# One tensor per block of tokens for x and the output, block-wise start, and a last norm in wide steps

**Profile.** One profiled execution on the slowest core, in us unless ns is written; L12 is line 12 of the kernel. 1 busy time (PEld: TensorE's weight loads), 2 busy tenths in 40 slices (PEclk: granted clock), 3 DMA queues, 4 the chain that ended last, 5 costly groups with the idle time before them and its releaser, 6 DMA issues.

```text
span 5330.9 us, 86441 instructions; the slowest of 8 cores (5268.6 to 5330.9 us)
## 1 busy us (share of the span) xinstructions
PE 5016.8 (94%) x34613; PEld 3348.4 (63%) x34630; DVE 1909.2 (36%) x3832; ACT 981.3 (18%) x2104; POOL 225.1 (4%) x429
## 2 busy tenths in 40 slices
PE   3999999998999999999999999999999999999990
PEld 2666666676655666666666666666666566666660
DVE  4322222342535333333532222335444533333351
ACT  2201010155234000001410101013003510000020
POOL 0000000000000000000000000000000000000000
PEclk8999999998988999999999999999999999999995
DMA  6777687443424364554477768654544344343449
GB/s 122 128 109 131 104 129 110 79 79 55 71 74 78 59 90 72 74 86 62 69 115 108 134 99 135 105 84 67 80 75 89 63 78 89 57 92 70 78 37 49
DMA packets 86121, 464.58 MB, mean 87 GB/s; under 512 B 8544, under 2 KB 27232, under 8 KB 43744
## 3 DMA queue, kind: packets, MB, share of 16 engines
q0 software_dynamic: 61200, 402.71, 48.8%
q1 hardware_dynamic: 24528, 56.34, 6.1%
HBM read 836.53 MB, written 25.18 MB: 162 GB/s over the span
## 4 chain that ended last, share of the span: by engine, by line
PE 93%; DVE 2%; SPq 1%; issue 1%; ACT 1%; DMA 1%; DVEq 0%; ACTq 0%
PE ps L296 93%; SPq L76 1%; ACT L302 1%; DVE t_sb L305 0%; DVE r_sb L372 0%; DMA xT_sb<-xT 0%; DMA pool_sb<-mdr 0%; PE ps L775 0%; DVE xT_sb L308 0%; ACT pool_sb L302 0%; ACT sq_sb L302 0%; ACT r_sb L302 0%; DVE pool_sb L305 0%; DVE acc_sb L305 0%; DVE t_sb L316 0%
## 5 line engine op out<-in xcount | busy, mean ns | idle before, releaser
L296 PE MATMUL ps<-h_sb,pool_sb 128*128 128x384 bf16 (+1 forms) x19968 | 2936.2, 309 | 49.9 <-DVE h_sb L312 49.9
L296 PEld LDWEIGHTS ps<-h_sb,pool_sb 128*128 128x128 bf16 x19968 | 1933.4, 97 | 1037.9 <-issue 68.5
L296 PE MATMUL ps<-pool_sb 128*128 128x384 bf16 (+2 forms) x11920 | 1707.5, 305 | 54.9 <-issue 29.2
L296 PEld LDWEIGHTS ps<-pool_sb 128*128 128x128 bf16 x11920 | 1153.7, 97 | 600.6 <-issue 59.4
L305 DVE TENSOR_TENSOR t_sb<-ps,r_sb 128x384 f32<-128x384 f32 (+1 forms) x1152 | 589.3, 513 | 1750.1 <-PE ps L296 1748.5
L302 ACT ACTIVATE t_sb<-t_sb 128x384 f32<-128x384 f32 (+1 forms) x576 | 280.4, 488 | 2654.8 <-DVE t_sb L305 2654.6
L308 DVE SCALAR_TENSOR_TENSOR xT_sb<-ps,xT_sb 128x384 f32<-128x384 f32 (+1 forms) x768 | 394.6, 514 | 770.9 <-PE ps L296 766.8
L305 DVE TENSOR_TENSOR pool_sb<-t_sb 128x384 bf16<-128x384 f32 (+1 forms) x576 | 296.7, 515 | 85.3 <-ACT t_sb L302 22.6
L76 POOL DMA_DIRECT2D pool_sb<-w x304 | 160.6, 529 | 3732.8 <-PE ps L296 3415.3
L296 PE MATMUL ps<-pool_sb,h_sb 128*128 128x256 bf16 (+1 forms) x1728 | 272.0, 321 | 21.4 <-DMA pool_sb<-mdr 13.3
L302 ACT ACTIVATE h_sb<-xT_sb,gains_sb 128x384 bf16<-128x384 f32 (+1 forms) x336 | 194.9, 580 | 283.9 <-DVE xT_sb L305 169.6
(11 more groups left out here) (67 smaller groups left out, 718.8 us busy)
## 6 DMA issues: line engine op xcount, KB each, us to landing
pool_sb<-w POOLq DMA_DIRECT2D x176, 1024.0 KB, 10.7
pool_sb<-w POOLq DMA_DIRECT2D x128, 704.0 KB, 7.6
pool_sb<-wk POOLq DMA_DIRECT2D x16, 1024.0 KB, 13.4
pool_sb<-wqT POOLq DMA_DIRECT2D x16, 1024.0 KB, 14.8
pool_sb<-wv POOLq DMA_DIRECT2D x16, 1024.0 KB, 13.5
pool_sb<-wo POOLq DMA_DIRECT2D x16, 1024.0 KB, 13.9
pool_sb<-conv_cv POOLq DMA_DIRECT2D x16, 1024.0 KB, 13.7
mdr<-pool_sb SPq DMA_DIRECT2D x8, 1024.0 KB, 15.0
```

The costliest lines, as they stand in the source:

```text
L296: return lambda e: e.matmul(o, l, r, start=start, stop=stop)
```

**Starting point.**

- time, median of 3 runs: 5319.11 us (5304.18 to 5322.03)
- profiled execution, its own time: 5332.64 us
- span of its slowest core (core 4): 5330.9 us
- spans of the 8 cores: 5268.6 to 5330.9 us
- TensorE matmul busy: 5016.8 us (94%)
- VectorE, ScalarE, GpSimd busy: 1909.2 (36%), 981.3 (18%), 225.1 us (4%)
- hardware DMA queue (x, output, memory matrices): 24528 packets, 56.34 MB, 6.1% of 16 engines' span
- chain that ended last: TensorE 93%, VectorE 2%, SyncE's queue 1%, DMA 1%

**Reference program.**

```python
# x: (1, 8192, 2048) f32, mem: (1, 256, 2048) f32, two layers, d_ff 5632
def swiglu(h, w13, w2):
    gate, up = jnp.split(h @ w13, 2, axis=-1)
    return (jax.nn.silu(gate) * up) @ w2

for i in range(2):
    x = x + 0.5 * swiglu(rmsnorm(x, ffn1_norm[i]), ffn1_w13[i], ffn1_w2[i])
    h = rmsnorm(x, mix_norm[i])
    x = x + (gmlp_mixer(h, ...) if i % 2 == 0 else short_conv_mixer(h, ...))
    x = x + mem_cross_attn(rmsnorm(x, xattn_norm[i]), rmsnorm(mem, mem_norm[i]), ...)
    x = x + 0.5 * swiglu(rmsnorm(x, ffn2_norm[i]), ffn2_w13[i], ffn2_w2[i])
return rmsnorm(x, final_norm)      # y = x * rsqrt(mean(x*x) + 1e-6) * gain
```

**Modification.** x and the output become three DRAM tensors each, one per block, laid out as SBUF holds them: for a partition, four chunks of one block are one run of 6144 bytes (4128 for the third block) instead of four rows of 1536 (1032) bytes at a pitch of 4104 bytes. x in SBUF is three tensors as well. At the start the copies of a block, half of them on ScalarE, stand directly before that block's first matmuls and statistics; one weight piece is loaded, and the others wait for the third quarter of the second block of x. Only that first piece is used block by block. In the last stage ScalarE multiplies x by the last gain in a step of its own after the square, and VectorE multiplies four chunks at a time by the inverse RMS, in four steps for each block, one after each of the columns 2 to 5 of the next block.

```diff
@@ -152,7 +152,7 @@
     def din(name, shape):
         return nc.dram_tensor(name, list(shape), F32, kind="ExternalInput").ap()
 
-    xT_d = din("xT", [D, NT]).rearrange("(c p) t -> p c t", p=128)
+    x_d = [din(f"x_{b}", [128, KC * n]).rearrange("p (c t) -> p c t", c=KC) for b, (_, n) in enumerate(BL)]
     memT_d = din("memT", [D, MEM]).rearrange("(c p) t -> p c t", p=128)
     gains_d = din("gains", [128, 11 * 16])
     ident_d = din("ident", [128, 128])
@@ -175,14 +175,15 @@
     wk_d = [din(f"wk_{l}", [8, 128, 4096]) for l in range(2)]
     wv_d = [din(f"wv_{l}", [8, 128, 4096]) for l in range(2)]
     wo_d = [din(f"wo_{l}", [8, 128, 4096]) for l in range(2)]
-    out_d = nc.dram_tensor("outT", [D, NT], F32, kind="ExternalOutput").ap().rearrange("(c p) t -> p c t", p=128)
+    out_d = [nc.dram_tensor(f"out_{b}", [128, KC * n], F32, kind="ExternalOutput").ap().rearrange("p (c t) -> p c t", c=KC)
+             for b, (_, n) in enumerate(BL)]
     mdr = [nc.dram_tensor(f"mdr_{l}", [4, 128, 4096], BF16, kind="Internal").ap() for l in range(2)]
     vdr = [nc.dram_tensor(f"vdr_{l}", [4, 128, 4096], BF16, kind="Internal").ap() for l in range(2)]
 
     def sb(name, shape, dt):
         return es.enter_context(nc.sbuf_tensor(name, list(shape), dt))
 
-    X = sb("xT_sb", [128, KC, NT], F32)
+    X = [sb(f"x{b}_sb", [128, KC, n], F32) for b, (_, n) in enumerate(BL)]
     H = sb("h_sb", [128, KC, NT], BF16)
     P = sb("pool_sb", [128, POOLB // 2], BF16)
     R = sb("r_sb", [128, NT], F32)
@@ -316,13 +317,14 @@
         return lambda e: e.tensor_copy(out=out, in_=in_)
 
 
+    x_tok = {}
     g_sem = sem("s_gains")
     dma(SP, gains[:, :, :].rearrange("p a b -> p (a b)"), gains_d, g_sem, writes=[("gains",)])
     for b, (t0, n) in enumerate(BL):
         for k in range(4):
             xs = sem(f"s_x{b}_{k}")
-            dma(SP, X[:, 4 * k:4 * k + 4, t0:t0 + n], xT_d[:, 4 * k:4 * k + 4, t0:t0 + n], xs,
-                writes=[("x", c, b) for c in range(4 * k, 4 * k + 4)])
+            x_tok[(b, k)] = dma(SP, X[b][:, 4 * k:4 * k + 4, :], x_d[b][:, 4 * k:4 * k + 4, :], xs,
+                                writes=[("x", c, b) for c in range(4 * k, 4 * k + 4)])
     c_sem = [sem(f"s_c{i}") for i in range(3)]
     dma(SP, cw[:, :, :].rearrange("p a b -> p (a b)"), cw_d, c_sem[0], writes=[("cw",)])
     dma(SP, lngb[:, :, :].rearrange("p a b -> p (a b)"), lngb_d, c_sem[1], writes=[("lngb",)])
@@ -349,7 +351,7 @@
 
     def post(d, b, gi, on=None):
         t0, n = BL[b]
-        xs = X[:, d, t0:t0 + n]
+        xs = X[b][:, d, :]
         if gi is not None:
             h, g = H[:, d, t0:t0 + n], gains[:, gi, d:d + 1]
             fn = ts(h, xs, g, None, ALU.mult) if on is DVE else act_fn(h, xs, AF.Copy, scale=g)
@@ -506,7 +508,7 @@
                     reads=[(stg, dh, d2) for dh in range(2) for d2 in range(4)], writes=[("dr", l, side, h)])
 
 
-    def ffn(l, f, nxt, lead=1, side=None, last=False):
+    def ffn(l, f, nxt, first=False, side=None, last=False):
         hid = TR.alloc(0, GS * NT * 2)
         HID = pv(0, BF16, [GS, NT])
 
@@ -527,14 +529,17 @@
         for g in range(NG):
             j0 = 0
             if g == 0:
-                ws = [load(w13_d[(l, f)][j], 4096, 256) for j in range(lead)]
+                wk, W = load(w13_d[(l, f)][0], 4096, 256)
+                if first:
+                    POOL.wait([x_tok[(1, 2)]])
                 for b in range(NB):
-                    for j, (wk, W) in enumerate(ws):
-                        gb, ub = unit(j, W, wk, b)
-                        if j == 0:
-                            stats([b])
-                        finish(j, b, gb, ub)
-                j0 = lead
+                    if first:
+                        for d in range(KC):
+                            post(d, b, 0, on=DVE if d % 2 else ACT)
+                    gb, ub = unit(0, W, wk, b)
+                    stats([b])
+                    finish(0, b, gb, ub)
+                j0 = 1
             for jl in range(j0, GS):
                 wk, W = load(w13_d[(l, f)][g * GS + jl], 4096, 256)
                 gbs = [proj(W, wk, 0, b) for b in range(NB)]
@@ -567,12 +572,13 @@
                         wk, W2 = ws[d // 2]
                         down(W2, wk, d % 2, d, b)
                         post(d, b, None)
+                        job(ACT, [act_fn(X[b][:, d, :], X[b][:, d, :], AF.Copy, scale=gains[:, 10, d:d + 1])],
+                            reads=[("x", d, b), ("gains",)], writes=[("x", d, b)])
                         if d == 1 and b > 0:
                             stats([b - 1])
                             todo = final_steps(b - 1)
-                        if d > 1:
-                            for _ in range(-(-len(todo) // (KC - d))):
-                                todo.pop(0)()
+                        elif d > 1 and todo:
+                            todo.pop(0)()
                 stats([NB - 1])
                 for fn in final_steps(NB - 1):
                     fn()
@@ -591,17 +597,17 @@
     o_sem = sem("s_out")
 
     def final_steps(b):
+
         t0, n = BL[b]
 
-        def step(c):
-            xs = X[:, c, t0:t0 + n]
-            job(DVE, [stt(xs, xs, gains[:, 10, c:c + 1], R[:, t0:t0 + n], ALU.mult, ALU.mult)],
-                reads=[("x", c, b), ("r", b), ("gains",)], writes=[("x", c, b)])
-            if c % 4 == 3:
-                dma(SP, out_d[:, c - 3:c + 1, t0:t0 + n], X[:, c - 3:c + 1, t0:t0 + n], o_sem,
-                    reads=[("x", i, b) for i in range(c - 3, c + 1)])
-
-        return [(lambda c=c: step(c)) for c in range(KC)]
+        def step(k):
+            cs = slice(4 * k, 4 * k + 4)
+            xk = [("x", c, b) for c in range(4 * k, 4 * k + 4)]
+            job(DVE, [tt(X[b][:, cs, :], X[b][:, cs, :], R[:, t0:t0 + n].unsqueeze(1).to_broadcast([128, 4, n]), ALU.mult)],
+                reads=xk + [("r", b)], writes=xk)
+            dma(SP, out_d[b][:, cs, :], X[b][:, cs, :], o_sem, reads=xk)
+
+        return [(lambda k=k: step(k)) for k in range(4)]
 
     def gmlp(nxt):
         CHB = [min(ch // 3, 2) for ch in range(9)]
@@ -838,13 +844,9 @@
                  lambda b: [(gr, fc, b) for fc in range(KC)], nxt)
 
 
-    for b in range(NB):
-        for d in range(KC):
-            post(d, b, 0, on=DVE)
-        flush_pend()
     set_ring([0, 1, 2, 3, 4, 5])
+    ffn(0, 0, 1, first=True, side=memory_side(0, 3, 6, 7))
     dma(POOL, ident[:, :], ident_d, c_sem[2], writes=[("ident",)])
-    ffn(0, 0, 1, lead=3, side=memory_side(0, 3, 6, 7))
     set_ring([4, 5, 6, 7])
     gmlp(2)
     xattn(0, 4)
```

More of the change, by code:

```diff
@@ L950, in _prep @@
         m = dict(shared)
-        m["xT"] = np.ascontiguousarray(xs.T)
+        xT = xs.T.reshape(16, 128, NT).transpose(1, 0, 2)
+        for b, (t0, n) in enumerate(BL):
+            m[f"x_{b}"] = np.ascontiguousarray(xT[:, :, t0:t0 + n]).reshape(128, KC * n)
         in_maps.append(m)
@@ L964 @@
     res = run_bass_kernel_spmd(nc, in_maps, core_ids=list(range(NCORES)))
-    outs = [np.asarray(r["outT"]).T for r in res.results]
+    outs = []
+    for r in res.results:
+        parts = [np.asarray(r[f"out_{b}"]).reshape(128, KC, n).transpose(2, 1, 0).reshape(n, D) for b, (_, n) in enumerate(BL)]
+        outs.append(np.concatenate(parts, axis=0))
     outs = [outs[0]] + [o[2:] for o in outs[1:]]
```

**After the run.** The kernel now needs 2.6% less time.

The changed kernel takes 5174.6 us (median of 4 runs: 5173.61, 5174.06, 5175.15 and 5354.02 us) beside 5315.67 us for the kernel before on the same chip: ratio 0.9736, 95% interval 0.9714 to 0.9759. That is 141 us less. The forecast was 5185 us with 5155 to 5230 us as its range. Some executions, like the one of 5354.02 us, ran with the cores of one die at a lower granted clock; the ratios leave them out, and where the profiled execution of an experiment was one of them, only cores of its other die are read.

The account below looks back on a forecast made before the run. The transfers of x and of the output were taken as the limit at the two ends, TensorE in the middle; gains of 36 + 31 + 4 + 64 = 135 us took 5319 to about 5185 us, range 5155 to 5230 us.

Parts of the forecast that it names:

- The stores at the end: Tail, after the last norm: 89 us of output stores become 25 us at 100 GB/s, gain 64 us.
- floor of 70 GB/s: Tail: lowest rate expected for the new output stores, from a 1 MB store landing in 15.0 us; 100 to 150 likely.
- The stall inside the last matmuls: Tail: TensorE's 29.2 us stall amid the stores and the half clock of 15 matmuls behind it go, about 31 us.
- The start: Head: x and one weight load take 59 us at 160 GB/s; gain about 36 us.
- the first unit of matmuls: Head: TensorE's first unit is through all blocks near 63 us instead of 99 us.
- The order of the work: Head: each block's copies, matmuls and statistics follow its own arrival, five weight loads wait; gain about 36 us.
- The last norm: Tail: the norm ending 12.4 us after the last matmuls saves some 4 us through four wide steps.

**Why the prediction was right, and right in part by luck.**

The main cause: the rows of x and of the output lay at a pitch of 4104 bytes, each starting 8 bytes further off a 64-byte boundary of memory than the last, and the stores of the output crawled, at 48 GB/s on average over the last 141 us with the DMA engines busy for 91% of that time. The change put the runs on such boundaries as a side effect of its layout (the third block's runs of 4128 bytes at least on 32-byte ones). The old kernel with nothing but 14 tokens of padding in x and the output, a pitch of 4160 bytes, took 5174.2 to 5177.8 us on a chip where without the padding it takes 5284 to 5295 us, and the changed kernel took 5174.6 us. The changed kernel with only the old output tensor went back to 5276 and 5292 us. The padding changes a row's start and its distance from the next together. That the start is what counts was not tested by itself; for it speaks that the changed kernel's runs, 24576 bytes apart, six times 4096, stored at 339 GB/s.

**The stores at the end: right direction, wrong reason, too small.** The prediction saw DMA engines that were full at 43 GB/s in a stretch of 10 us and named "short rows at a pitch of 4104 bytes", with runs of 6 KB as the cure, at an assumed 100 GB/s: 64 us, and 4 us more for the shorter last norm. On the core that was compared the stretch from the last statistics of TensorE to the end shrank from 103.4 to 11.3 us, 92 us; on all eight it shrank by 64.5 to 95.8 us. The last stores ran at 339 GB/s. Short pieces were innocent: in pieces of 1536 and 1032 bytes, but from aligned rows, the old kernel stored in bursts of 225 to 375 GB/s. The prediction's floor of 70 GB/s was read off a store of 1 MB in the old kernel that shared the engines with weight loads, and it said little about a store alone. The Trainium skill, DMA: Bandwidth & Descriptors, Specifications, asks for at least 512 bytes a transfer and names read-modify-write below that; both the slow and the fast pieces here are larger, so by that rule alone the stores would not have been slow, and the padding run decides. Its section How a descriptor splits into AXI transactions lets a read start only at 256-byte boundaries, so that a row that starts elsewhere also fetches the bytes before it. By an estimate from that rule a row fetches 96 bytes in vain on average at 4160 bytes and 124 at 4104, which is nearly the same; the stretch of the start with x beside the weight loads moved 297 instead of 160 GB/s, so that rule is not what separates the two.

**The stall inside the last matmuls: right.** The prediction took 31 us for a stall without a releaser amid the stores and the half clock behind it. The stretch between the first and the last statistics of the last stage shrank by 34.6 us. With the old layout but no store in flight the stall was gone as well (no wait of that kind on any core, where there had been 23.6 to 30.8 us), so it is the slow stores that cause it. By what path they hold TensorE up no row shows.

**The start: the failed step.** The prediction divided the bytes of x and of one weight load by 160 GB/s, 59 us, and took the first unit of matmuls to be through all blocks 4 us later, at 63 us, for a gain of 36 us. The third block's matmuls in fact began at 76 us and ended at 82.5 us, and the gain at the start was 17 us. The DMA engines were as good as done at 60 us; what set the pace was left out of the sum: between a block's matmuls and the next block's TensorE waits 17.33 and 16.29 us for the statistics (a square root on ScalarE and a reciprocal of 2.55 us on VectorE), for the products of that block's gate behind them, and then for sixteen copies, squares and additions. With the weight loads not held the first block came 12.7 us later, and these two waits stayed what they were.

**The order of the work: nothing net once the rows are padded.** The prediction gave the block-wise order and the held weight loads the whole gain at the start. Up to the statistics of the memory side, the mark by which the starts are compared, the old order with padded rows takes 134.1 us and the new one 133.9 us. With the rows of x as they were, the new order with its held loads came there at 135.6 to 148.4 us by core, against 149.3 to 153.3 us before, so it is worth something where the reads are slow. It starts TensorE sooner, at 27 instead of 50 us, and then makes it wait between the blocks. Within it the hold on the weight loads earns its place: without it the kernel took 5185.1 and 5187.2 us.

**The last norm: small either way.** The prediction had 4 us. Sixteen narrow steps took 6.46 us in the padded kernel and the four wide ones 4.66 us, 1.8 us less. The stretch from the second block's statistics to the third's took 23.5 to 23.8 us in the changed kernel beside 22.7 to 23.0 us in the padded one; wide steps of 1.75 us each stand in VectorE's queue among the third block's additions there, and ScalarE has its extra pass. No run parts the two.

The two largest errors, on the core compared 19 us too much at the start and 24 us too little in the stores and the last norm, nearly cancelled. That the forecast came within 11 us of the measured time is in part this luck: its mechanism was only half the right one.

**What to carry to other kernels.**

Where DMA engines are full and move little, look first at where the rows start in memory: pad the pitch (here from 4104 to 4160 bytes) before the layout or the order is rewritten, and try it as the first experiment, since it is one line in the kernel and one where its inputs or results are laid out. A slow store also costs where it isn't waited for, here as a stall of TensorE of 24 to 31 us with no releaser. And when a block-wise start is sized, add the small engines' passes for each block to the transfers: they come one after the other.

**What the runs showed of the hardware that was not expected.**

- The same stores, in pieces of 1536 and 1032 bytes, ran at 48 and 58 GB/s on average on the two cores read, with the DMA engines full or nearly so (shares of 0.91 and 0.97), when the rows lay at 4104 bytes, and at 225 to 375 GB/s in bursts when they lay at 4160 bytes. Reads suffered less, 160 against 297 GB/s in a stretch in which weight loads ran beside them. How far a start may be off, whether 32 bytes would do for short pieces, and whether the start or the distance of the rows is what counts, was not tried. What the memory does with such a store is not shown by any row.
- A queue of slow stores holds up an engine that waits for none of them: 23.6 to 30.8 us of "issue" on TensorE on all eight cores, gone on all with the stores held.
- The kernel before spread over 5268.6 to 5330.9 us by core, the changed one over 5159.1 to 5173.5 us, the padded one over 5164.7 to 5172.6 us. Over half of the spread was in the slow stores: from the last stage's first statistics to the end the cores took 155.4 to 193.5 us before, 66.7 to 68.8 us after and 66.5 to 69.5 us padded. The rest was in the middle, where two cores took 20 to 29 us longer than the others at a lower mean clock.
